# A two-model block chain on one core: output projections begun inside three mixers' ends, norms of the differential heads in other groups, norm rows spread by transposes, and a compression on quarters of the array

### What does this kernel compute?

```python
def even_mixer(h, ...):                      # 4 HGRN heads and 4 retention heads of 128
    o_h = rmsnorm(o_h, hgrn_norm) * silu(gate)
    o_r = rmsnorm(o_r, ret_norm) * silu(gate)
    return concatenate([o_h, o_r]) @ w_out

def compress_blocks(k, pos_emb, w1, w2):     # k [B,T,2,64] -> [B,31,2,64], for keys and for values
    blocks = windows_of_32(k, stride=16) + pos_emb
    flat = blocks.reshape(b_, 31, 2, 32 * 64)
    return silu(flat @ w1) @ w2

def _diff_attention(x, ...):                 # 8 heads, each [512, 128] after the values
    a = p[:, :, 0] - lam * p[:, :, 1]
    o = a @ v
    return (_rms_norm(o, subln) * (1 - lam_init)).reshape(b, s, -1) @ w_o
```

### What does the change do?

Norm rows: the spread of a norm column to a row tile is a transpose instead of a product with the identity. Even mixer: two output projections are begun before and between the spreads of the last four heads, the spreads alternate between banks 6 and 7, and a spread waits for the norm of the head before the previous one. Odd mixer: one compression handles keys and values and both groups with 64x64 weights on quarters of the array, into banks 7 and 6, started by a product of the identity with zeros; its weights are loaded once; both second products follow the value projection; the first output projection is interleaved with the last head pair's steps. Differential attention: the first four heads' tiles are turned, rounded and split inside the end of the attention; the norms of heads 4 to 6 and of head 7 are apart; two output projections are begun between the turns of heads 4 to 7; head 7 is scaled by VectorE instead of GpSimd.

```diff
+        self.outputs_from = {stage: (by_tile(self.ffn[stage][0]), by_tile(self.ffn[stage][1]), "h_lo_ready", HT * i) for i, stage in enumerate(FFNS)}
+        self.outputs_from["even"] = (by_tile(self.even_o_hi), by_tile(self.even_o_lo), "o_lo_ready", O_FROM["even"])
+        self.outputs_from["odd"] = (by_tile(self.odd_o_hi), by_tile(self.odd_o_lo), "o_lo_ready", O_FROM["odd"])
+        self.outputs_from["diff"] = (self.diff_o_hi, self.diff_o_lo, "o_lo_ready", O_FROM["diff"])
...
-        self.cmp_w1 = self.tile("cmp_w1", [P, CMP_BLOCK, P], F32, cs)
+        self.cmp_w1 = self.tile("cmp_w1", [P, CMP_BLOCK, 2, NSA_HD], F32, cs)
...
+def advance(steps, count):
+    for _ in range(count):
+        next(steps, None)
 
 
 def run_between(front, back, every):
@@ -345,12 +360,14 @@
     run(back)
 
 
-def run_together(front, back, every):
+def run_together(front, back, every, filling):
 
     for i, _ in enumerate(front):
         if i % every == every - 1:
             next(back, None)
-    run(back)
+    for _ in back:
+        next(filling, None)
+    run(filling)
...
-        row = e.matmul(k.bank[6][:, P * t:P * (t + 1)], k.rms[:, 2, t:t + 1].broadcast_to([P, P]), k.ident[:, :], start=True, stop=True)
+        row = e.transpose(k.bank[6][:, P * t:P * (t + 1)], k.rms[:, 2, t:t + 1].broadcast_to([P, P]), k.ident[:, :])
...
-def pe_outputs(k, e, w, stage, x_hi, x_lo, x_sem, x_from):
-    for n, p in enumerate(k.projections[stage][-KT:]):
-        run(pe_feature(k, e, w, p, x_hi, x_lo, x_sem, x_from))
+def pe_output(k, e, w, stage, n):
+
+    hi, lo, ready, first = k.outputs_from[stage]
+    return pe_feature(k, e, w, k.projections[stage][n - KT], hi, lo, k.S[ready], first)
+
+
+def pe_outputs(k, e, w, stage, begun=()):
+
+    for n in range(KT):
+        run(begun[n] if n < len(begun) else pe_output(k, e, w, stage, n))
...
+def spread_bank(k, head):
+
+    return k.bank[7 if head > HG_HEADS and head % 2 else 6]
...
-        w.wait_ge(k.S["head_normed"], head)
+        w.wait_ge(k.S["head_normed"], head if head <= HG_HEADS else head - 1)
         for t in range(TT):
-            rows = e.matmul(k.bank[6][:, P * t:P * (t + 1)], k.head_rms[:, 2, TT * head + t:TT * head + t + 1].broadcast_to([P, P]), k.ident[:, :],
-                            start=True, stop=True)
+            rows = e.transpose(spread_bank(k, head)[:, P * t:P * (t + 1)], k.head_rms[:, 2, TT * head + t:TT * head + t + 1].broadcast_to([P, P]), k.ident[:, :])
...
+        begun.extend(pe_output(k, e, w, "even", n) for n in range(2))
+        advance(begun[0], HG_HEADS)
         for h in range(HG_HEADS):
             spread_head(HG_HEADS + h)
+            advance(begun[1], HG_HEADS // 2 if h < 2 else 0)
...
+        begun.append(act_feature(k, e, w, projections[-KT]))
+        advance(begun[0], 2)
...
-    def compress(i):
+    begun = [pe_output(k, e, w, "odd", 0)]
+    feature = lambda i, at_six=None: pe_feature(k, e, w, projections[i], by_tile(k.x_hi), by_tile(k.x_lo), k.S["x_lo_ready"], X_FROM["odd"], at_six)
+
+    def compress():
+
+        w.wait_ge(k.S["odd_zeroed"], 4)
+        w.wait_ge(k.S["row_ready"], ROW_OF["odd"] + 1)
+        for i in range(2):
+            e.matmul(k.bank[7 - i][:, 0:NC], k.ident[:, :], k.cmp_hidden[:, i, 0:NC], start=True, stop=False)
         for p in range(CMP_BLOCK):
-            product = e.matmul(k.bank[7][:, 0:NC], k.cmp_w1[:, p, :], k.cmp_blocks[:, i, p, 0:NC], start=(p == 0), stop=(p == CMP_BLOCK - 1))
-        product.then_inc(k.S["cmp_product"], 1)
+            for i in range(2):
+                for grp in range(GROUPS):
+                    rows, out = HALVES[grp][0], HALVES[grp][i]
+                    product = e.matmul(k.bank[7 - i][out, 0:NC], k.cmp_w1[rows, p, i, :], k.cmp_blocks[rows, i, p, 0:NC], start=False, stop=(p == CMP_BLOCK - 1))
+                    if p == CMP_BLOCK - 1:
+                        product.then_inc(k.S["cmp_product"], 1)
...
+            queries = feature(6 + n) if n + 1 < NSA_PAIRS else begun[0] if n == NSA_PAIRS else iter(())
...
-    w.wait_ge(k.S["cmp_kv_blocks"], 2)
-    compress(0)
+    w.wait_ge(k.S["cmp_kv_blocks"], 4)
+    compress()
     run(pe_tokens(k, e, w, projections[4], ODD_VALUE_COLUMNS, X_FROM["odd"]))
-    w.wait_ge(k.S["cmp_silu"], 1)
+    w.wait_ge(k.S["cmp_silu"], 2)
     e.matmul(k.bank[7][:, 0:NCP], k.cmp_w2[:, 0, :], k.cmp_hidden[:, 0, :], start=True, stop=True).then_inc(k.S["cmp_product"], 1)
-    queries = feature(5)
-    for _ in range(KT // 2):
-        next(queries)
-    w.wait_ge(k.S["cmp_w1_v_loaded"], 16)
-    w.wait_ge(k.S["cmp_kv_blocks"], 4)
-    w.wait_ge(k.S["cmp_k_by_act"], 6)
-    compress(1)
-    run(queries)
     w.wait_ge(k.S["cmp_repeated"], 1)
-    w.wait_ge(k.S["cmp_silu"], 2)
-    e.matmul(k.bank[7][0:64, 0:P], k.cmp_hidden2[:, :, :].rearrange("p r c -> p (r c)"), k.cmp_w2[:, 1, :], start=True, stop=True).then_inc(k.S["cmp_product"], 1)
+    e.matmul(k.bank[6][0:64, 0:P], k.cmp_hidden2[:, :, :].rearrange("p r c -> p (r c)"), k.cmp_w2[:, 1, :], start=True, stop=True).then_inc(k.S["cmp_product"], 1)
+    run(feature(5))
     w.wait_ge(k.S["odd_values"], 2 * TT)
     w.wait_ge(k.S["cmp_v"], 4)
     attention()
-    pe_outputs(k, e, w, "odd", k.odd_o_hi, k.odd_o_lo, k.S["o_lo_ready"], O_FROM["odd"])
+    pe_outputs(k, e, w, "odd", begun)
+
+
+def features_bank(k, n):
+
+    return k.bank[n % 2 if n < 4 else n - 2]
...
-    if n >= 4:
-        w.wait_ge(k.S["o_lo_ready"], O_FROM[stage] + n - 3)
+    if n in (2, 3):
+        w.wait_ge(k.S["o_lo_ready"], O_FROM[stage] + n - 1)
     for t in range(TT):
-        turned = e.transpose(k.bank[2 + n % 4][:, P * t:P * (t + 1)], out[:, t, P * n:P * (n + 1)], k.ident[:, :])
+        turned = e.transpose(features_bank(k, n)[:, P * t:P * (t + 1)], out[:, t, P * n:P * (n + 1)], k.ident[:, :])
...
+    w.wait_ge(k.S["cmp_silu"], 2)
+    e.tensor_copy(k.cmp_hidden2[:, :, :], k.cmp_hidden[:, 1, :].unsqueeze(1).broadcast_to([P, 2, NCP])).then_inc(k.S["cmp_repeated"], 1)
...
+SUB_NORMS = ((0, 4), (4, 7), (7, 8))
...
-    run_together(heads(), attention(), 2)
-    for n in range(DIFF_HEADS):
-        if n < 4:
+    def early_features():
+        for n in range(KT // 2):
+            w.wait_ge(k.S["rope_sin_part"], 2 * DIFF_HEADS)
             w.wait_ge(k.S["diff_scaled_by_pool"], n + 1)
-        else:
-            w.wait_ge(k.S["diff_scaled_by_dve"], (n - 4) // 2 + 1)
-            w.wait_ge(k.S["diff_scaled_by_pool"], 4 + (n - 3) // 2)
-        pe_to_features(k, e, w, "diff", k.diff_out, n)
-    pe_outputs(k, e, w, "diff", k.diff_o_hi, k.diff_o_lo, k.S["o_lo_ready"], O_FROM["diff"])
+            pe_to_features(k, e, w, "diff", k.diff_out, n)
+            yield
+
+    run_together(heads(), attention(), 2, early_features())
+    begun = [pe_output(k, e, w, "diff", n) for n in range(2)]
+    w.wait_ge(k.S["o_lo_ready"], O_FROM["diff"] + KT // 2)
+    advance(begun[0], 4)
+    w.wait_ge(k.S["diff_scaled_by_dve"], 1)
+    pe_to_features(k, e, w, "diff", k.diff_out, 4)
+    advance(begun[1], 2)
+    w.wait_ge(k.S["diff_scaled_by_pool"], 5)
+    pe_to_features(k, e, w, "diff", k.diff_out, 5)
+    w.wait_ge(k.S["diff_scaled_by_dve"], 2)
+    pe_to_features(k, e, w, "diff", k.diff_out, 6)
+    advance(begun[1], 2)
+    w.wait_ge(k.S["diff_scaled_by_dve"], 3)
+    pe_to_features(k, e, w, "diff", k.diff_out, 7)
+    pe_outputs(k, e, w, "diff", begun)
...
+    def early_features():
+        for n in range(KT // 2):
+            yield
+            act_to_features(k, e, w, "diff", k.diff_o_hi, n, k.subln_gain[:, 0:1])
...
-    run_together(heads(), attention(), 2)
-    w.wait_ge(k.S["diff_out"], DIFF_HEADS)
-    for n in range(4):
-        act_to_features(k, e, w, "diff", k.diff_o_hi, n, k.subln_gain[:, 0:1])
-    run(sub_norm(4, DIFF_HEADS))
+    run_together(heads(), attention(), 2, early_features())
+    begun = [act_feature(k, e, w, projections[-KT])]
+    advance(begun[0], 2)
+    sub_norm(1)
+    sub_norm(2)
     for n in range(4, DIFF_HEADS):
         act_to_features(k, e, w, "diff", k.diff_o_hi, n, k.subln_gain[:, 0:1])
-    act_outputs(k, e, w, "diff")
+    act_outputs(k, e, w, "diff", begun)
...
+    def sub_mean(group):
+        hs = slice(*SUB_NORMS[group])
+        w.wait_ge(k.S["diff_squares"], 2 * SUB_NORMS[group][1])
         e.tensor_scalar(by_head(k.diff_rms[:, 0, hs, :]), by_head(k.diff_rms[:, 0, hs, :]), 1.0 / P, SUBLN_EPS, MUL, ADD).then_inc(k.S["diff_sub_sum"], 1)
-        w.wait_ge(k.S["diff_lam_exp"], 2 + done // 2)
+
+    def sub_scales(group):
+        hs = slice(*SUB_NORMS[group])
+        w.wait_ge(k.S["diff_lam_exp"], 2 + group)
         e.reciprocal(by_head(k.diff_rms[:, 2, hs, :]), by_head(k.diff_rms[:, 1, hs, :])).then_inc(k.S["diff_sub_sum"], 1)
-        for h in range(first, last):
-            if first and h % 2 == 0:
-                o = k.diff_out[:, :, P * h:P * (h + 1)]
-                w.wait_ge(k.S["diff_sub_sum"], done + 2)
```

(111 more changed lines are left out.)

51 lines of the change are left out of this document (23 added, 28 removed).

### What does the profiler show before the change?

How to read it: one execution, slowest core, us unless ns; L and a number is a source line. 1 busy time by engine, 2 the same in 40 slices (tenths; PEclk the granted TensorE clock), 3 DMA queues, 4 the chain that set the end, 5 groups by cost and what they waited for, 6 DMA issues and landing times.

```text
span 2500.8 us, 28338 instructions
## 1 busy us (share of the span) xinstructions
PE 2427.7 (97%) x11428; PEld 1932.9 (77%) x11428; DVE 1238.7 (50%) x1925; ACT 864.2 (35%) x1366; POOL 393.5 (16%) x326
## 2 busy tenths in 40 slices
PE   8989999999999999999999999999999989999997
PEld 6878788888887666888888878888877768888886
DVE  5653443433334776433333465553347874555522
ACT  5323232322234665322322332222234543323221
POOL 1210021110012543211100121110012231111101
PEclk9999999999998999999999899999999999999998
DMA  4112122222232110222222122222221102222221
GB/s 142 59 68 76 43 91 95 93 93 95 93 127 95 47 57 27 94 85 101 90 100 98 65 76 93 99 85 99 97 93 58 51 18 85 91 95 93 90 98 65
DMA packets 60033, 207.45 MB, mean 83 GB/s; under 512 B 7968, under 2 KB 8224, under 8 KB 59520
## 3 DMA queue, kind: packets, MB, share of 16 engines
q1 hardware_dynamic: 57456, 193.37, 22.3%
q0 software_dynamic: 2448, 12.29, 1.4%
HBM read 203.53 MB, written 2.10 MB: 82 GB/s over the span
## 4 chain that ended last, share of the span: by engine, by line
PE 90%; DVE 4%; ACT 2%; issue 1%; POOL 1%; DMA 0%; POOLq 0%; DVEq 0%; SPq 0%; ACTq 0%
PE bank L390 25%; PE bank L391 24%; PE bank L392 24%; PE bank L440 1%; PE bank L442 1%; PE bank L441 1%; PE bank L1367 1%; POOL square_sum L508 1%; PE bank L1999 1%; PE bank L1340 1%; PE bank L1330 1%; PE bank L2015 1%; PE bank L1310 1%; DVE hgrn_diff_and_q_dec L1049 1%; ACT nsa_probs L1472 1%
## 5 line engine op out<-in xcount | busy, mean ns | idle before, releaser
L390 PE MATMUL bank<-x_hi,weight_hi 128*128 128x512 f32 x1824 | 742.7, 407 | 15.5 <-DVE x_lo L632 9.7
L374 DVE TENSOR_TENSOR weight_lo<-weight_raw,weight_hi 128x1024 fp32r<-128x1024 f32 (+3 forms) x372 | 461.8, 1242 | 543.2 <-ACT weight_hi L366 542.9
L391 PE MATMUL bank<-x_hi,weight_lo 128*128 128x512 f32 x1824 | 726.3, 398 | 0.0
L392 PE MATMUL bank<-x_lo,weight_hi 128*128 128x512 f32 x1824 | 725.7, 398 | 0.0
L366 ACT ACTIVATE weight_hi<-weight_raw 128x1024 fp32r<-128x1024 f32 (+3 forms) x372 | 380.9, 1025 | 454.0 <-PE bank L392 396.7
L390 PEld LDWEIGHTS bank<-x_hi,weight_hi 128*128 128x128 f32 x1824 | 345.7, 190 | 118.8 <-issue 31.3
L392 PEld LDWEIGHTS bank<-x_lo,weight_hi 128*128 128x128 f32 x1824 | 345.6, 189 | 84.0
L391 PEld LDWEIGHTS bank<-x_hi,weight_lo 128*128 128x128 f32 x1824 | 346.0, 190 | 81.1 <-issue 3.1
L508 POOL TENSOR_TENSOR square_sum<-square_sum,square 128x512 f32<-128x512 f32 x55 | 80.5, 1463 | 652.1 <-ACT square L499 650.4
L1732 POOL TENSOR_SCALAR nsa_probs<-nsa_probs,nsa_stats 128x512 f32<-128x512 f32 (+2 forms) x64 | 80.1, 1263 | 112.2 <-DVE nsa_stats L1606 112.2
L610 DVE TENSOR_TENSOR residual<-residual,bank 128x512 f32<-128x512 f32 x56 | 38.5, 687 | 105.1 <-PE bank L392 105.1
(11 more groups left out here) (372 smaller groups left out, 3565.8 us busy)
## 6 DMA issues: line engine op xcount, KB each, us to landing
weight_raw<-in_weights SPq DMA_DIRECT2D x332, 512.0 KB, 3.4
weight_raw<-in_weights SPq DMA_DIRECT2D x32, 384.0 KB, 3.1
cmp_w<-in_cmp_w POOLq DMA_DIRECT2D x2, 2048.0 KB, 9.0
nsa_bias<-in_alibi POOLq DMA_DIRECT2D x8, 512.0 KB, 3.9
residual<-in_x SPq DMA_DIRECT2D x8, 256.0 KB, 6.1
out<-weight_raw SPq DMA_DIRECT2D x6, 256.0 KB, 2.1
weight_raw<-in_weights SPq DMA_DIRECT2D x4, 304.0 KB, 2.7
ret_decay<-in_ret_decay POOLq DMA_DIRECT2D x1, 1024.0 KB, 5.0
```

The source lines that it names most:

```text
L374: e.tensor_tensor(k.w_lo[u % SLOTS][:, 0:n * c], k.raw[:, u % SLOTS, 0:n * c], k.w_hi[u % SLOTS][:, 0:n * c].bitcast(F32), SUB).then_inc(k ...
L390: e.matmul(bank, hi[:, i, :], x_hi[:, at, :], start=(at == 0), stop=False)
L391: e.matmul(bank, lo[:, i, :], x_hi[:, at, :], start=False, stop=False)
L392: product = e.matmul(bank, hi[:, i, :], x_lo[:, at, :], start=False, stop=(at == p.tiles - 1))
```

### What were the times without the change?

| | us |
|---|---|
| median of 3 runs (2498.8 to 2500.86) | 2500.68 |
| the profiled execution, its own time | 2502.86 |
| its span | 2500.8 |
| TensorE busy in it | 2427.7 (97%) |
| VectorE busy | 1238.7 (50%) |
| ScalarE busy | 864.2 (35%) |
| GpSimd busy | 393.5 (16%) |
| granted TensorE clock, mean | 0.982 |

### What did the forecast say?

The prediction took TensorE, 97% busy, to bound the kernel. Its terms, 6.5 + 8.2 + 11.3 + 6 + 0.7, summed to 32.7 us off, for an expected 2468 us, range 2460 to 2478.

### Did it help?

Faster: a run takes 1.4% less time than it did.

| | before | after |
|---|---|---|
| median of the runs, us | 2500.03 | 2464.1 (2461.94 to 2465.45) |
| ratio, with its 95% interval | | 0.9856 [0.9839, 0.9873] |
| span of the profiled execution | 2500.8 | 2461.1 |
| TensorE busy | 2427.7 | 2391.3 |
| granted clock, mean | 0.982 | 0.990 |

The kernel is 35.9 us faster (the median before is here that of four runs). The two profiled executions differ by 39.7 us, so 3.8 us of what their traces show is not in the medians. L407 to L409 are L390 to L392 of before, L881 is L853, L1353 is L1310, L1374 is L1330, and L1484 is L1443.

What follows compares the result with a forecast made beforehand.

Steps and rivals of the forecast that it cites:

- The compression: Odd mixer: one quarter-array compression instead of two full-array ones, products, half clock and wait together 11.3 us off.
- The spreads: Thirteen spreads in TensorE's stream outside the even mixer's end: transposes instead of products, 0.5 us each, 6.5 us off.
- The even mixer's end: Begun output products fill 9.5 us at clock 0.57: 7.5 us off, and 0.7 more from meeting the full clock.
- the half clock: Behind the second compression: one compression instead of two spares 4.7 us at clock 0.52, 2.3 us off.
- the products themselves: Compression: 256 quarter-array instructions at about 0.033 us take 8.5 us, against twice 8.19 us: 8 us off.
- the wait before the first scores: Odd mixer: the value copies leave the 2.72 us wait, 1 us off.
- The differential mixer: Its end: idle time and half-clock turns shrink to covered turns, about 8 us off, 2 given back through VectorE: 6 off.
- The odd mixer's end: The last output tile needs the last head pair, so only 0.7 us is gained.
- The strongest way to slower: Compression: quarter-array loads don't overlap, half clock, about 0.25 us each: added 48 us, about 2524 us; chance of slower 0.02.

### Why was the prediction right?

The forecast was 2468 us, from 32.7 us off; measured were 2464.1 us, 35.9 off. The direction of each large term held. The compression was taken 3.3 us too small, mostly because the forecast overlooked what the low clock cost, and two small terms had the wrong sign or nothing in them; the misses partly cancel.

**The main cause.** TensorE bounds the kernel (97% busy), and the change takes work, idle time and half-clock time out of its stream. The largest part is the compression: from its first instruction to the first scores of the odd mixer TensorE needs 28.5 us instead of 43.0. With the compression of before put back alone, the changed kernel took 2482.3 us, 18.2 more, and the stretch 43.1 us; put alone into the kernel before it gave 11.5 us. Next come the even mixer's end (7.3 us), the differential mixer (6.5 us) and 13 other spreads (6.5 us, an estimate at 0.5 each). A good part of all this is clock: in the two profiled executions the granted clock stands at 0.50 for about 95 us before and 50 after. Of the 45 us between them 13.7 lie at the compression, 10.2 at the even end, 10.2 in the differential mixer, 6.8 in the pooling mixer and 4.2 at the end of the kernel. They cost time only where TensorE has work.

The parts do not add up by the runs that take one back: the old compression costs 18.2 us, the spreads as products 12.9, no begun output products 11.7, the early turns moved behind the attention 3.0. That is 45.8 us against 35.9. Of the difference, 3.7 us are the stop that came with the spreads as products (told under the spreads), and the rest is open; each of these figures carries about 4 us either way. The norms of the differential heads in other groups, the second bank and the earlier wait of the even spreads were not tried alone.

**The spreads.** The forecast took 0.5 us for each of 13 norm columns spread by four transposes (one instruction each) and not by four products (two instructions each), as 1.02 less 0.50 us. Inside a stream of products a spread in fact holds TensorE for 0.81 us as products and 0.35 as transposes, 0.46 less. The one stretch with a single spread and nothing else changed took 148.4 us in three kernels with products and 147.95 us in five with transposes, so the step held. The stretch with five of them is 2.5 us shorter (277.6 to 275.1 us), but other kernels with transposes took 273.7 to 276.7 us there, so that figure alone shows little. The kernel with all 17 as products took 12.9 us more, of which 3.7 were a stop of 1.97 us inside the compression and a low clock behind it, and not at a spread.

**The even mixer's end.** Forecast 8.2 us, measured 7.3 (7.8 less half a microsecond for a spread that was counted above). Covering the norms' chain with output products worked: 9.5 us at a clock of 0.57 with only four spreads became a full stretch at 1.00. What the step left out are the stops behind it: the first output projection reaches its last tiles before VectorE has split them, and waits 0.64 and 1.02 us. Without begun products this end was 4.7 us longer, and with spreads as products 1.6 longer, so the begun products are most of its gain and not all.

**The compression: 11.3 us forecast, 14.6 measured, the term most off.** The forecast added 8 us for the products, 2.3 for the half clock behind the second compression and 1 for a shorter wait. It read 0.128 us for each of the 64 full-array instructions as their pace. That is a mean over two clocks: they start 110 ns apart at the full clock, and 213 ns after it fell, 5.4 us into the first compression and 6.0 us into the second. The kernel before shows the fall inside the first one and the half clock behind it:

```profile
741.00:749.30 8.30, 8.30 (x63) 8.30 (x63) 2.66 (x4) 5.05 (x7) 0.00 (x0) 0.81 0.17 63
749.30:752.50 3.20, 3.20 (x13) 3.20 (x14) 0.79 (x1) 0.91 (x2) 0.53 (x1) 0.50 0.51 118
```

By parts, between the first instruction of the compression and the first scores:

- the products themselves: 128 full-array instructions at 0.110 us make 14.1 us, and the new compression takes 4.3: 9.8 off, where 8 were forecast. The forecast took 0.033 us for each of the 256 quarter-array instructions; they took 0.015. It had one sign of overlap, pairs on half arrays that start 0.11 us apart, and counted less overlap than four quarters give: with all instructions of one quarter in a row the same 256 took about 22 us;
- the half clock: 2.5 us inside the two compressions (8.5 and 8.0 us instead of 14.1 in all), 1.6 in the value projection behind the first (15.2 to 13.6 us) and about 2.1 behind the second: 6.2 off, where 2.3 were forecast. The forecast saw only the last of these;
- the wait before the first scores: forecast 1 us shorter, measured 1.4 longer, 4.08 us instead of 2.72. The copies of the compressed values did leave it, but a weight split of VectorE (1.23 us, from 753.94) now ends just before the scaling of the first queries (755.20), while TensorE is done with that projection at about 753.5; ScalarE's share of that split was late as it first evacuated the values and gates.

**The differential mixer.** Forecast 6 us as 8 less 2, measured 6.5: behind the last value product 9.8 us are gained (55.7 to 45.9 us up to the last output tile), and the attention is about 3.3 us longer, as the early heads' rounding and splitting sit in the chain of its last units: TensorE waits there 2.5 us in two stops for the split of an early head. With these four turns moved behind the attention it was 3.9 us shorter again, and the whole stretch 1.4 us longer: both signs of the step held; the 2 us given back and the 8 us gained were each taken too small.

**The odd mixer's end.** Forecast 0.7 us, measured nothing: from the first scores to the last output tile 242.5 us before and 242.8 after. The begun projection then needs the last head pair itself (0.53 us of wait), and no run shows a gain from it.

**The rest of the difference of the two traces**, about 5 us of 39.7, is work that the change doesn't touch. The pooling mixer has 2.9 us less beside its two spreads; its first 15 us run at a clock of 0.66 in the one trace and of 0.75 in the other, on nearly the same instructions (windows of 15.0 and 13.5 us, before and after):

```profile
1408.00:1423.00 15.00, 12.15 (x60) 11.47 (x58) 4.90 (x10) 4.89 (x7) 0.52 (x1) 0.66 0.19 67
```

```profile
1381.50:1395.00 13.50, 10.62 (x61) 10.00 (x60) 4.92 (x10) 4.89 (x7) 0.52 (x1) 0.75 0.19 58
```

That this is chance, other runs show. The kernel before with only its compression changed has the same code in this mixer and took 414.1 us for the stretch where the kernel before took 417.1; its clock stood at 0.50 for 13.7 us of it, not 20.5. Four other kernels with these spreads as transposes took 414.5 to 414.8 us with 17.1 us at 0.50, the changed one 413.2 with 13.7. A comparison of two traces carries some microseconds of this. The sum of the terms, 6.5 + 7.3 + 14.6 + 6.5 - 0.3 = 34.6 us, is 1.3 us below the measured 35.9.

**The strongest way to slower**, quarter loads that do not overlap at the half clock, at about 0.25 us each, did not come. What the run in series showed of it: without overlap and at the half clock one costs 0.102 us, so even this case would have added about 10 us to the compression's 16.5 and not 48.

### What carries over to other kernels?

Small products that use a quarter of the array are worth most when neighbours in the stream go to different quarters: here the order alone made 3.93 or 22 us of the same 256 instructions, and in the slow order the clock also fell, for 20.5 us. When a pace is read from a trace, look at the granted clock inside the row: a mean over both clocks hides what the clock alone costs. Where a chain over other engines ends a stage, the first tiles of the next projection are the filling; look then for the tile that the filling itself needs, since the wait moves there. Work for VectorE and ScalarE put inside a stage in which TensorE already waits for VectorE comes back partly as length of that stage, here 3.9 us; its gain is what it spares behind, here 5.3 us, less that.

### What did the runs show of the hardware?

- Quarter-array instructions of 31 columns: 15 ns each with the four quarters in turn, 56 ns in series at the full clock, 102 ns in series at the half clock. A full-array one takes 110 ns at the full clock and 213 ns at the half clock.
- The 4 us burst in turn left the clock at 1.00. It fell to 0.50 after 5.4 and 6.0 us of full-array compression and after 4.9 us of the series, with TensorE busy throughout. Whether a longer burst in turn would keep the clock, no run shows. The page "TensorE: Matmul & The Clock Gate" of the Trainium skill (Part 1) describes two clock states that follow the engine's recent activity; the traces agree in that a stretch stands at 1.00 or at 0.50, and values between are windows that hold both.
- In two of the kernels, both with the spreads as products, TensorE stood for 1.97 and 1.98 us before the 229th of the 256 instructions, with "issue" as the only cause that the profile names. The changed kernel and two others, with the same 256 instructions in the same order, did not stop. In both kernels with the stop it stands before the 3497th product of TensorE's stream, and a packet of 16 KB on the instruction queue had started 0.37 and 0.25 us before it. The spreads as products put 44 more instructions ahead of the compression; without them the 3497th product is the 17th of the value projection, behind the burst, where the two others show nothing and the changed kernel 0.22 us between two starts that are 0.14 apart elsewhere:

```profile
735.58 0.30 PE L457 MATMUL bank<-weight_hi,x_hi 128*128 128x304 f32 x1
735.80 0.30 PE L458 MATMUL bank<-weight_lo,x_hi 128*128 128x304 f32 x1
```

This points to the supply of instructions to a stream that takes one each 15 ns, but no run tried it, and the cause stays open; it took 2 to 4 us.
